# Nine row buffers instead of six, dots spread behind the route selections, eight PSUM banks for the first output, and the second half's products and W computed for two chunks at once

## The chip, the core and the metric

The kernel runs on one core of a Trainium2 chip. The metric is the device time of one execution in microseconds. The kernel before takes 1949.08 us (median of 3 runs, 1948.33 to 1950.69). PE is the matrix engine, DVE the vector engine, ACT the scalar engine, POOL the GpSimd engine, SP the engine that only issues transfers. POOL also issues the indirect transfers that gather rows of a table by index.

## The reference

One layer of a hybrid encoder for 576 frames (512 prompt, 64 sample) of 1024 channels. Three branches (mLSTM, forgetting attention, cross-attention to 256 memory tokens) are merged by gates and projected by `w_out`; then follows a retrieval layer (PEER) and a final norm:

```python
x = x + (g_m * a_m + g_f * a_f + g_c * a_c) @ p['w_out']
x = x + peer_ffn(rmsnorm(x, p['norm_ffn']), p['peer_wq'], p['peer_keys'], p['peer_u'], p['peer_v'])
# peer_block, per token, 8 heads:
s = einsum(tok @ wq, keys)                       # 2 x 128 sub-key scores per head
top_s, top_i = top_k(s, 16)                      # per half
best, j = top_k(all 256 sums, 16); g = softmax(best)
act = gelu(einsum('phkd,pd->phk', u[eidx], tok)) # dots with the chosen rows of u
out = einsum('phk,phkd->pd', g * act, v[eidx])   # weighted sum of the chosen rows of v
```

`u` and `v` have 16384 rows of 1024 numbers. Everything is float32; the kernel reaches float32 accuracy on PE by splitting each operand in two bfloat16 parts (high and low) and doing three products (`w_hi*x_hi`, `w_hi*x_lo`, `w_lo*x_hi`).

## The kernel before

**Stages.** Projections, branches and gates take the first 590 us. The 576 tokens are then split in two sets: B, the first 384 (`TD`), are served densely, A, the other 192, sparsely. The stages in order:

- First output (`w_out`, set A), 8 tiles of 24 matmuls (192 wide), 590 to 614 us. Tile j goes to PSUM bank `j % 2`, so PE waits for DVE to have added tile j-2 into `xT`. ACT and DVE make the high and low part of the scaled `xT` and its squares. Then ACT issues the load of the sub-keys (`keys`), which the first key scores need.
- First query projection (set A), 16 tiles, to 660 us; DVE picks the top 16 of each score row. Then the second output (set B), while DVE selects the routes of set A.
- Second query projection (set B), 16 tiles of 24 matmuls (384 wide), 704 to 788 us. After each tile come the key scores, and DVE selects (`top16`). From the fifth tile on DVE also takes one dot per tile.
- First half of PEER, 788 to 1374 us: 128 chunks of 128 experts. Chunk c: PE multiplies all B tokens by the 128 rows of `u` (24 matmuls), ACT applies gelu and writes the result `hb` to memory (`hd`). In chunks 0 to 47 DVE makes the route selections (`pairs_of`, five of them, the first of which stands ahead, beside the second output). In chunks 48 to 111 ("one-hot phase", 48 steps) DVE builds one-hot matrices for 8 tokens a step, PE multiplies them to the gate matrix G, ACT writes it to `gsb`, of which six of eight blocks go to memory (`gd`).
- Second half of PEER, to 1918 us: for chunk c, DVE multiplies G by the gelu'd `hb` to W (`gated`, one instruction for the six blocks reloaded in `Gb` and one for the two kept in `gsb`), ACT rounds it to `W_hi`, DVE subtracts to `W_lo` (`w_low`), and PE multiplies the 128 rows of `v` by it, into all 8 banks. `load_gh` brings `Gb` and `Hb` for four chunks (a group).
- Final norm, to the end.

**Weights.** All weights come as "units" of 128 x 1024 (512 KB). SP loads unit n into one of 4 raw slots once the low half of unit n-4 is made; ACT rounds it to `w_hi` (one of 8 slots, when PE has used unit n-8), POOL subtracts to `w_lo` (`low_half`, L601), in the second half DVE does (`unit_low`, L1828). SP's queue is in order, and `load_gh` for group g stands in it just ahead of the four units of that group. It waits for `w_mul >= (g-1)*4`, that is until the products of group g-2 are made.

**Set A, sparse.** POOL gathers, for each of 192 columns of chosen experts, 128 rows of `u` (512 KB) into a ring of `RG` = 6 row buffers (`fetch`, L627), DVE takes one dot over each (`dot`, L1699). In the second half it gathers 192 of `v` (`fetch_v`, L660) and DVE adds them up (`combine`, `x_combine`; 1.5 per chunk). Where a fetch stands in POOL's order is a table: `row_chunk(s)` gives the chunk behind whose low half fetch s is issued. Fetch s waits for dot s-6. POOL is in order, so a fetch that waits also holds the low halves behind it.

**Numbers that set the order** (L97 to L130): `RG` = 6, `DOTS_WQ` = 12 dots in the second query projection (tiles 4 to 15), `DOTS_EARLY` = 6 dots behind each of the four remaining route selections, `EARLY_AT` the chunks of their fetches, `DOTS_WAIT` = 24 dots ahead of the one-hot phase, then 2 per one-hot step with 4 extra in the second, and the last 32 behind it. `LAG` = 3: rows are combined three chunks behind the product. `FIRST_W`: which W parts ACT rounds within the last chunks of the first half.

**Per-chunk order on DVE in the second half**: gated(c), unit_low(c+2), w_low(c-1), combine(c-3), and every second time x_combine. `wb`, the product before rounding, has two slots, one per chunk. All of `Gb`, `Hb`, `wb` lie beside the W ring.

## Time and profile before

| what | us |
|---|---|
| median of 3 runs | 1949.08 |
| the profiled execution's own time | 1950.22 |
| its span | 1948.4 |
| PE busy | 1831.7 (94%) |
| DVE busy | 1574.2 (81%) |
| POOL busy | 1044.2 (54%) |
| ACT busy | 866.4 (44%) |
| mean granted clock of PE | 0.982 |

The span is the profiler's stretch from the first to the last event; the execution's own time is 1.8 us more, for what lies around it. Busy shares are means over stages with different limits: PE is below 50 us in every 50 us window of the second half, and of the stretch 950 to 1050 us, while it is full from 1050 to 1300 us. A matmul's 0.33 us in a row overlaps the next; a tile of 24 takes 3.9 us at 384 columns. The ranking of shares on the page says nothing on which wait ends last in a stage; the timelines and the chain do. In the listing of waits, PE waits most for `W_lo` (28.4 us, 48 times), ACT's `w_hi` for `v` units (121.6 us, 58 times), and POOL's low halves for ACT (445.7 us, which costs nothing by itself).

### The profile page before, as it was taken

How to read it: one execution, taken by the hardware profiler on the slowest of the kernel's cores; microseconds unless marked ns; L12 is line 12 of the kernel's file. 1: busy time of each engine (PE TensorE's matmuls, PEld its weight loads, DVE VectorE, ACT ScalarE, POOL GpSimd, SP SyncE). 2: the span in 40 equal slices, each digit the busy share in tenths (PEclk: the TensorE clock that was granted, in tenths of full speed). 3: DMA queues.
4: the chain of work that ended last, by engine and by line, in shares of the span. 5: the costliest groups of instructions: out<-in, count | busy, mean ns of one | idle time of the engine just before them, and what ended most of it. 6: DMA issues, size and time to landing. Idle time of an engine off the chain costs nothing.

```text
span 1948.4 us, 34657 instructions
## 1 busy us (share of the span) xinstructions
PE 1831.7 (94%) x12542; PEld 1201.4 (62%) x12542; DVE 1574.2 (81%) x3131; ACT 866.4 (44%) x1374; POOL 1044.2 (54%) x671
## 2 busy tenths in 40 slices
PE   9999999999997989999969999998999999999995
PEld 7647777777777756566536666664555555555553
DVE  7975566554366679999889999986789999999997
ACT  6444446655445534333336566552333333333331
POOL 3732222222346758677688888888444454455441
PEclk9999999999999989999989999998999999999997
DMA  5722114223355545678899999999999999999993
GB/s 202 221 98 101 44 56 130 91 86 127 121 154 174 174 146 181 208 270 282 293 379 354 414 414 416 415 362 396 376 371 376 377 387 389 387 389 384 386 382 115
DMA packets 178078, 517.62 MB, mean 266 GB/s; under 512 B 19032, under 2 KB 61024, under 8 KB 177448
## 3 DMA queue, kind: packets, MB, share of 16 engines
q1 hardware_dynamic: 85280, 246.22, 35.1%
q0 software_dynamic: 55296, 201.35, 27.7%
q10 hardware_dynamic: 37384, 68.50, 9.7%
q8 instruction: 70, 1.15, 0.2%
q14 instruction: 48, 0.39, 0.1%
HBM read 458.55 MB, written 57.46 MB: 265 GB/s over the span
## 4 chain that ended last, share of the span: by engine, by line
PE 44%; DVE 23%; DMA 18%; issue 7%; ACT 3%; POOL 2%; SPq 1%; ACTq 0%; DVEq 0%; POOLq 0%
PE ps L1938 19%; DMA raw<-in_v_units 15%; PE ps L2057 10%; PE ps L1954 3%; DVE rows L1699 3%; DMA rows<-in_u_rows,rowi 3%; ACT w_hi L725 2%; DVE accS L1848 2%; POOL w_lo L601 2%; PE ps L2440 1%; PE ps L2211 1%; DVE W_lo L1865 1%; PE ps L2393 1%; PE ps L2394 1%; POOL rows L627 1%
## 5 line engine op out<-in xcount | busy, mean ns | idle before, releaser
L601 POOL TENSOR_TENSOR w_lo<-raw,w_hi 128x1024 bf16<-128x1024 f32 x253 | 553.9, 2197 | 486.8 <-ACT w_hi L725 445.7
L725 ACT ACTIVATE w_hi<-raw 128x1024 bf16<-128x1024 f32 x381 | 399.3, 1050 | 298.6 <-DMA raw<-in_v_units 121.6
L660 POOL DMA_INDIRECT rows<-in_v_units,rowi x192 | 267.4, 1393 | 280.5 <-DVE accS L1848 248.8
L2440 PE MATMUL ps<-W_hi,w_hi 128*128 128x384 bf16 x992 | 325.3, 328 | 31.5 <-DVE W_lo L1865 28.4
L1938 PE MATMUL ps<-h_hi,w_hi 128*128 128x384 bf16 x1024 | 338.5, 331 | 16.7 <-ACT hb L1119 16.7
L1938 PE MATMUL ps<-h_lo,w_hi 128*128 128x384 bf16 x1024 | 338.3, 330 | 0.0
L1938 PE MATMUL ps<-h_hi,w_lo 128*128 128x384 bf16 x1024 | 338.1, 330 | 0.0
L2440 PE MATMUL ps<-W_lo,w_hi 128*128 128x384 bf16 x992 | 324.6, 327 | 0.0
L2440 PE MATMUL ps<-W_hi,w_lo 128*128 128x384 bf16 x992 | 324.5, 327 | 0.0
L1699 DVE CUSTOM_DVE_ANT_0 rows<-rows,ps 128x1024 f32<-128x1024 f32 x192 | 227.5, 1214 | 40.2 <-DMA rows<-in_u_rows,rowi 39.1
L627 POOL DMA_INDIRECT rows<-in_u_rows,rowi x192 | 202.0, 1052 | 100.4 <-DVE dots L1699 56.6
L2057 PE MATMUL ps<-act_hi,w_hi 128*128 128x288 bf16 x640 | 183.4, 287 | 0.1
L2057 PE MATMUL ps<-act_lo,w_hi 128*128 128x288 bf16 x640 | 183.4, 287 | 0.0
L2057 PE MATMUL ps<-act_hi,w_lo 128*128 128x288 bf16 x640 | 183.3, 286 | 0.0
L1828 DVE TENSOR_TENSOR w_lo<-raw,w_hi 128x1024 bf16<-128x1024 f32 x124 | 151.1, 1218 | 32.9 <-ACT w_hi L725 32.9
L2440 PEld LDWEIGHTS ps<-W_hi,w_hi 128*128 128x128 bf16 x992 | 97.0, 98 | 120.6 <-DVE W_lo L1865 56.1
L1179 ACT ACTIVATE W_hi<-wb 128x384 bf16<-128x384 f32 x128 | 66.3, 519 | 236.0 <-DVE wb L1879 236.0
L1848 DVE SCALAR_TENSOR_TENSOR accS<-rows,wsp,accS 128x1024 f32<-128x1024 f32 x127 | 162.3, 1278 | 0.1
L1119 ACT ACTIVATE hb<-ps 128x384 f32<-128x384 f32 x128 | 62.6, 489 | 224.0 <-PE ps L1938 185.0
L1938 PEld LDWEIGHTS ps<-h_hi,w_hi 128*128 128x128 bf16 x1024 | 101.2, 99 | 84.1 <-ACT hb L1119 10.6
L1938 PEld LDWEIGHTS ps<-h_hi,w_lo 128*128 128x128 bf16 x1024 | 101.1, 99 | 68.6 <-issue 3.6
L1938 PEld LDWEIGHTS ps<-h_lo,w_hi 128*128 128x128 bf16 x1024 | 101.1, 99 | 64.7 <-issue 3.2
(470 smaller groups left out, 3486.1 us busy)
## 6 DMA issues: line engine op xcount, KB each, us to landing
raw<-in_u_units SPq DMA_DIRECT2D x128, 512.0 KB, 5.7
raw<-in_v_units SPq DMA_DIRECT2D x128, 512.0 KB, 10.6
raw<-in_units SPq DMA_DIRECT2D x123, 512.0 KB, 3.4
hd<-hb ACTq DMA_DIRECT2D x128, 192.0 KB, 5.9
Hb<-hd SPq DMA_DIRECT2D x32, 768.0 KB, 8.0
gd<-gsb ACTq DMA_DIRECT2D x48, 384.0 KB, 8.9
Gb<-gd SPq DMA_DIRECT2D x32, 576.0 KB, 5.9
gz<-stage ACTq DMA_DIRECT2D x24, 288.0 KB, 2.1
```

The costliest lines, as they stand in the source:

```text
L601: pool.tensor_tensor(w_lo[:, k % RING, :], raw[:, k % RAW, :], w_hi[:, k % RING, :], ALU.subtract).then_inc(lo_ready, 1)
L627: pool.indirect_dma_start(out=rows[:, s % RG, :], out_offset=None, in_=a["u_rows"], in_offset=bass.IndirectOffsetOnAxis(ap=rowi[:, s:s + 1 ...
L660: pool.indirect_dma_start(out=rows[:, (ND + n) % RG, :], out_offset=None, in_=table, in_offset=bass.IndirectOffsetOnAxis(ap=index, axis=0))\
L725: act.activation(w_hi[:, k % RING, :], raw[:, k % RAW, :], ACT.Copy).then_inc(hi_ready, 1)
L1119: act.activation(hb[:, k % 2, :], ps[:, k % 2, 0:TD], ACT.Gelu_apprx_tanh).then_inc(gelu_done, 1)
L1179: act.activation(W_hi[:, slot, 0:TD], wb[:, slot % 2, 0:TD], ACT.Copy).then_inc(w_hi_done, 1)
L1699: dve.tensor_tensor_reduce(out=rows[:, s % RG, :], in0=rows[:, s % RG, :], in1=tok, scale=1.0, scalar=0.0, op0=ALU.mult, op1=ALU.add, accu ...
L1828: dve.tensor_tensor(w_lo[:, (U_V + c) % RING, :], raw[:, (U_V + c) % RAW, :], w_hi[:, (U_V + c) % RING, :], ALU.subtract).then_inc(lo_read ...
L1848: dve.scalar_tensor_tensor(out=accS[:, :], in0=row, scalar=wsp[:, s:s + 1], in1=accS[:, :], op0=ALU.mult, op1=ALU.add).then_inc(comb_done, 1)
L1938: last = pe.matmul(ps[:, bank + half, 0:n], w[:, slot, col:col + P], x(k)[:, half * n:(half + 1) * n], start=(k == 0 and w is w_hi and x i ...
L2057: last = pe.matmul(ps[:, 6 + half, 0:HALF], w[:, n % RING, k * P:(k + 1) * P], x[:, k, half * HALF:(half + 1) * HALF], start=(m == 0), sto ...
L2440: ins = pe.matmul(ps[:, d, 0:TD], w[:, slot, d * P:(d + 1) * P], x[:, k, 0:TD], start=(first and w is w_hi and x is W_hi), stop=False)
```

## The change

Five edits.

1. The ring of row buffers has 9 instead of 6. The three new ones lie in the last 12 KB per partition of `xg_lo` and the selections' scratch (TOP is lowered by 3 rows); `xg_lo` is read by PE until the end of the second query projection. So before that only six are filled (`RG_WQ` = 6), through `row_at`, which turns the slot numbers so that fetches 0 to 5 fall on the old six.
2. The table of dots and fetches: 6 dots (every second tile) instead of 12 in the second query projection, 9 instead of 6 behind each of four route selections, 18 instead of 24 ahead of the one-hot phase. The sum up to that phase, 60, is as before. No fetch but the first six stands in the projection; nine stand behind chunk 0, then nine at `EARLY_AT` = 7, 17, 27, 37. Fetch s waits for dot s-9.
3. The first output writes tile j to bank j (8 banks), without waiting for DVE; instead, the first tile of the query projection waits for all eight additions.
4. `keys` is loaded by ACT in step 1 of that output and not after step 7.
5. Second half: `gated`, `w_high` and `w_low` take two chunks each (a pair). `Gb`, `Hb` and `wb` of odd number now lie where the activations `h_hi`, `h_lo` of the first half lie, so `load_gh(1)` and the second pair's product wait until PE has used all of `u` (`unit_used >= U_V`). `LAG` is 2 pairs. Per pair DVE's order is gated(p), unit_low of two units, w_low(p-1), two combines, one x_combine.

```diff
-RG = 6
+RG, RG_WQ = 9, 6
-LAG = 3
+LAG = 2
-FIRST_W = {6: (0,), 7: (1, 2, 3)}
-DOTS_WQ, DOTS_AT = 12, 4
+FIRST_W = {6: (0,), 7: (1,)}
+DOTS_WQ, DOTS_AT = 6, 4
-DOTS_EARLY = 6
-DOTS_WAIT, DOTS_HELD = 24, 4
-EARLY_AT = (8, 16, 25, 33)
+DOTS_EARLY = 9
+DOTS_WAIT, DOTS_HELD = 18, 4
+EARLY_AT = (7, 17, 27, 37)
...
+def row_at(n):
+    return (n + RG - RG_WQ) % RG
...
         W_hi = sb("W_hi", [P, RING, TD], BF16)
         W_lo = sb("W_lo", [P, RING, TD], BF16)
-        wb = sb("wb", [P, 2, TD], F32)
-        Gb = [sb(f"Gb{b}", [P, NBK, GRP, TBLK], F32) for b in range(2)]
-        Hb = [sb(f"Hb{b}", [P, GRP, TD], F32) for b in range(2)]
+        wb = [sb("wb0", [P, 2, TD], F32)]
+        Gb = [sb("Gb0", [P, NBK, GRP, TBLK], F32)]
+        Hb = [sb("Hb0", [P, GRP, TD], F32)]
         assert used[0] <= TOP
+        used[0] = ACT_HI + D * 4
+        Gb.append(sb("Gb1", [P, NBK, GRP, TBLK], F32))
+        Hb.append(sb("Hb1", [P, GRP, TD], F32))
+        wb.append(sb("wb1", [P, 2, TD], F32))
...
+            sp.wait_ge(unit_used, U_V)
             load_gh(1, 1, None)
...
-                x = n - (U_WQ2 + RING + DOTS_AT + 1)
-                if 0 <= x < DOTS_WQ:
-                    fetch(RG + x, (dot_done, x + 1))
...
-                    fetch(s, (dot_done, s - RG + 1))
+                    fetch(s, (dot_done, s - RG + 1) if s >= RG else None)
...
             for j in range(KT):
                 high_unit(U_OUT + j + RING)
+                if j == 1:
+                    act.dma_start(keys[:, :, :], a["keysT"]).then_inc(keys_in, 16)
                 if j:
                     out_high_a(j - 1)
             out_high_a(KT - 1)
-            act.dma_start(keys[:, :, :], a["keysT"]).then_inc(keys_in, 16)
...
-                act.wait_ge(w_mul, c + 1)
-                act.activation(W_hi[:, slot, 0:TD], wb[:, slot % 2, 0:TD], ACT.Copy).then_inc(w_hi_done, 1)
+                act.wait_ge(w_mul, c + 2)
+                act.activation(W_hi[:, slot:slot + 2, :], wb[slot // 2 % 2][:, :, :], ACT.Copy).then_inc(w_hi_done, 2)
...
-                    w_high(i * RING + (k - 2), (k - 2) % RING)
+                    if k % 2:
+                        w_high(i * RING + (k - 3), (k - 3) % RING)
...
-                if 0 <= q - DOTS_AT < DOTS_WQ:
-                    dot(q - DOTS_AT)
+                if q >= DOTS_AT and q % 2 == 0:
+                    dot((q - DOTS_AT) // 2)
...
+                if p == 1:
+                    dve.wait_ge(unit_used, U_V)
...
-            for c in range(NCH + LAG):
-                if c < NCH:
-                    gated(c)
-                if N_VLOW <= c + 2 < NCH:
-                    unit_low(c + 2)
-                if 1 <= c <= NCH:
-                    w_low(c - 1)
-                s = c - LAG
+            for p in range(NCH // 2 + LAG):
+                if 2 * p < NCH:
+                    gated(p)
+                for c in (2 * p + 2, 2 * p + 3):
+                    if N_VLOW <= c < NCH:
+                        unit_low(c)
+                if 1 <= p <= NCH // 2:
+                    w_low(p - 1)
+                i = p - LAG
...
-                if j >= 2:
-                    pe.wait_ge(x2_ready, j - 1)
-                tile(n % RING, lambda k: mg_hi[:, k, mA], lambda k: mg_lo[:, k, mA], j % 2, n=NA, halves=1,
+                tile(n % RING, lambda k: mg_hi[:, k, mA], lambda k: mg_lo[:, k, mA], j, n=NA, halves=1,
                      ready=None if j else 0, split=g_mlo).then_inc(unit_used, 1)
...
-                if q >= 2:
-                    pe.wait_ge(q_evac, q - 1)
+                pe.wait_ge(*((q_evac, q - 1) if q >= 2 else (x2_ready, KT)))
```

POOL's order from the end of the second query projection into the first chunks, before: one fetch (`rows<-in_u_rows`) ahead of each of the projection's last low halves, then three and three around chunk 8.

```order
L627 DMA rows<-in_u_rows,rowi 128x1024
L601 TENSOR_TENSOR w_lo<-raw,w_hi 128x1024
L627 DMA rows<-in_u_rows,rowi 128x1024
L601 TENSOR_TENSOR w_lo<-raw,w_hi 128x1024
L627 DMA rows<-in_u_rows,rowi 128x1024
L601 TENSOR_TENSOR w_lo<-raw,w_hi 128x1024 x8
L627 DMA rows<-in_u_rows,rowi 128x1024 x3
L601 TENSOR_TENSOR w_lo<-raw,w_hi 128x1024
L627 DMA rows<-in_u_rows,rowi 128x1024 x3
```

The same place on POOL now:

```order
L612 TENSOR_TENSOR w_lo<-raw,w_hi 128x1024 x5
L638 DMA rows<-in_u_rows,rowi 128x1024 x9
L612 TENSOR_TENSOR w_lo<-raw,w_hi 128x1024 x7
L638 DMA rows<-in_u_rows,rowi 128x1024 x3
L612 TENSOR_TENSOR w_lo<-raw,w_hi 128x1024
L638 DMA rows<-in_u_rows,rowi 128x1024 x3
L612 TENSOR_TENSOR w_lo<-raw,w_hi 128x1024
L638 DMA rows<-in_u_rows,rowi 128x1024 x3
```

The projection's fetches have moved behind chunk 0, nine in one piece, and each later piece has three times three.

DVE at the start of the second half, before, with what each row waits for (`Gb0`, `Hb0` hold group 0, `Gb1`, `Hb1` group 1):

```order
L1878 TENSOR_TENSOR wb_178<-Hb0_181,Gb0_179 128x288 [waits b_evac,gh_in0,b_prod]
L1879 TENSOR_TENSOR wb_178<-Hb0_181,gsb_154 128x96
L1878 TENSOR_TENSOR wb_178<-Hb0_181,Gb0_179 128x288
L1879 TENSOR_TENSOR wb_178<-Hb0_181,gsb_154 128x96
L1865 TENSOR_TENSOR W_lo_177<-wb_178,W_hi_176 128x384 [waits w_hi_done]
L1878 TENSOR_TENSOR wb_178<-Hb0_181,Gb0_179 128x288 [waits w_lo_done]
L1879 TENSOR_TENSOR wb_178<-Hb0_181,gsb_154 128x96
L1828 TENSOR_TENSOR w_lo_54<-raw_52,w_hi_53 128x1024 [waits lo_ready,hi_ready]
L1865 TENSOR_TENSOR W_lo_177<-wb_178,W_hi_176 128x384 [waits w_hi_done]
```

And now:

```order
L1887 TENSOR_TENSOR wb0_178<-Hb0_180,Gb0_179 128x2x288 [waits b_evac,gh_in0,b_prod]
L1889 TENSOR_TENSOR wb0_178<-Hb0_180,gsb_154 128x2x96
L1887 TENSOR_TENSOR wb1_183<-Hb0_180,Gb0_179 128x2x288 [waits unit_used]
L1889 TENSOR_TENSOR wb1_183<-Hb0_180,gsb_154 128x2x96
L1834 TENSOR_TENSOR w_lo_54<-raw_52,w_hi_53 128x1024 [waits lo_ready,hi_ready]
L1834 TENSOR_TENSOR w_lo_54<-raw_52,w_hi_53 128x1024 [waits hi_ready]
L1872 TENSOR_TENSOR W_lo_177<-wb0_178,W_hi_176 128x768 [waits w_hi_done]
L1887 TENSOR_TENSOR wb0_178<-Hb1_182,Gb1_181 128x2x288 [waits w_lo_done,gh_in1]
L1889 TENSOR_TENSOR wb0_178<-Hb1_182,gsb_154 128x2x96
L1834 TENSOR_TENSOR w_lo_54<-raw_52,w_hi_53 128x1024 [waits hi_ready] x2
```

The first `W_lo` now stands behind the second pair's products, which wait for `unit_used`, and behind two low halves; the third product waits for group 1 (`gh_in1`) where before the fifth did.

## Rows read from the trace of the kernel before

**Rows 1.** The page: busy time by engine.

```profile
PE 1831.7 (94%) x12542; PEld 1201.4 (62%) x12542; DVE 1574.2 (81%) x3131; ACT 866.4 (44%) x1374; POOL 1044.2 (54%) x671
```

**Rows 2.** Windows: PE, PEld, DVE, ACT, POOL busy; granted clock, DMA share, GB/s.

```profile
900.00:950.00 50.00, 48.34 (x298) 28.84 (x296) 49.02 (x122) 19.69 (x29) 34.20 (x23) 1.00 0.75 256
950.00:1000.00 50.00, 40.63 (x245) 23.96 (x246) 38.31 (x61) 13.87 (x20) 42.13 (x34) 0.95 1.01 386
1550.00:1600.00 50.00, 46.90 (x282) 26.72 (x280) 47.01 (x66) 16.92 (x24) 25.00 (x18) 1.00 1.01 384
...
1565.00:1566.50 1.50, 0.99 (x7) 0.39 (x4) 1.40 (x2) 0.48 (x2) 0.00 (x0) 1.00 1.03 407
1571.00:1572.50 1.50, 0.99 (x7) 0.61 (x8) 1.50 (x2) 0.35 (x1) 0.80 (x1) 1.00 0.93 224
```

**Rows 3.** Timelines (start, length, idle before) and chain, first output.

```profile
601.89 0.24 PE L1938 MATMUL ps<-mg_hi,w_hi 128*128 128x192 bf16 x1 [2.27 <-DVE xT L1596]
620.32 0.49 PE L2284 MATMUL ps<-keys,qrA 128*128 128x128 f32 x2 [1.95 <-DMA keys<-in_keysT]
...
613.68 6.59 DMA keys<-in_keysT
```

**Rows 4.** Chain and DVE timeline in the second query projection.

```profile
721.16 3.90 PE ps L1938 x24
725.73 3.90 PE ps L1938 x24
...
786.29 1.22 DVE L1699 CUSTOM_DVE_ANT_0 rows<-rows,ps 128x1024 f32<-128x1024 f32 x1
791.53 1.22 DVE L1699 CUSTOM_DVE_ANT_0 rows<-rows,ps 128x1024 f32<-128x1024 f32 x1
```

**Rows 5.** DVE and POOL timelines from the last route selection on.

```profile
945.45 7.02 DVE L1783 COPY share<-tripA 128x192 f32<-128x192 f32 x1
952.60 1.20 DVE L1699 CUSTOM_DVE_ANT_0 rows<-rows,ps 128x1024 f32<-128x1024 f32 x1
953.74 1.21 DVE L1699 CUSTOM_DVE_ANT_0 rows<-rows,ps 128x1024 f32<-128x1024 f32 x1
992.04 1.22 DVE L1699 CUSTOM_DVE_ANT_0 rows<-rows,ps 128x1024 f32<-128x1024 f32 x1
...
954.08 0.95 POOL L627 DMA_INDIRECT rows<-in_u_rows,rowi  x1 [1.73 <-DVE dots L1699]
959.83 0.95 POOL L627 DMA_INDIRECT rows<-in_u_rows,rowi  x1 [0.16 <-issue]
...
DMA to landing us min/median/max: 4.2/7.6/12.1
```

**Rows 6.** Chain and SP at the turn from first to second half.

```profile
1335.18 15.82 DMA raw<-in_v_units
1352.51 21.93 PE ps L1938 x120
...
1365.08 0.39 SPq L541 DMA_DIRECT2D Gb<-gd  x1
1394.38 0.38 SPq L541 DMA_DIRECT2D Gb<-gd  x1
```

**Rows 7.** Chain, DVE, ACT and SP inside the second half.

```profile
1571.26 9.78 DMA raw<-in_v_units
...
1565.10 1.23 DVE L1828 TENSOR_TENSOR w_lo<-raw,w_hi 128x1024 bf16<-128x1024 f32 x1 [1.49 <-ACT w_hi L725]
...
1564.01 1.06 ACT L725 ACTIVATE w_hi<-raw 128x1024 bf16<-128x1024 f32 x1 [3.21 <-DMA raw<-in_v_units]
1566.64 1.06 ACT L725 ACTIVATE w_hi<-raw 128x1024 bf16<-128x1024 f32 x1 [1.16 <-DMA raw<-in_v_units]
...
1877.30 0.38 SPq L541 DMA_DIRECT2D Gb<-gd  x1
```

**Rows 8.** PE at the end of the second half.

```profile
1911.85 0.48 PE L2459 MATMUL ps<-W_hi,w_hi 128*128 128x384 bf16 x1 [7.47 <-DVE W_lo L1865]
```

69 lines of the change are left out of this document (35 added, 34 removed).

## The prediction

> **What bounds the kernel now.** I read the page first: PE is busy 94% of the span, DVE 81% [rows 1]. PE's missing 6% is what a change in order can win, so I looked for where it lies. In windows of 50 us it lies in two places: 950 to 1000 us, where PE has 40.6 of 50, and evenly through the whole second half, 46.9 of 50 in the window from 1550 [rows 2]. The chain of waits and the timelines then give five places where PE waits.
>
> First, the first output: PE waits 2.27 us for DVE's addition before tile 2, and later 1.95 us for `keys`, a transfer of 6.59 us issued only at 613.68 [rows 3].
>
> Second, the second query projection. Without dots PE does a tile and its key scores in 725.73-721.16 = 4.57 us. With one dot a tile, DVE sets the pace: 791.53-786.29 = 5.24 us [rows 4].
>
> Third, the 24 dots ahead of the one-hot phase. A dot costs 953.74-952.60 = 1.14 us, so 24 would take 27.4 us; they take from 952.60 to 993.2, 40.6 us. The reason is POOL: three fetches and one low half take it 959.83-954.08 = 5.75 us, 1.92 us a row, and the first of these fetches could not be issued before the first of these dots [rows 5]. DMA is full there too, 1.01 and 386 GB/s, while it had 0.75 in the 50 us before [rows 2].
>
> Fourth, the end of the first half. `v` unit 0 is issued at 1335.18, as soon as POOL, between its fetches, has made the low half that frees the raw slot. It takes 15.82 us, ACT and then PE wait for it, and PE's last five chunks of `u` run from 1352.51 to 1374.44 [rows 6].
>
> Fifth, the second half. `Gb` loads are issued at 1394.38 (group 3) and 1877.30 (group 31): 28 groups in 482.9 us, 17.25 us each [rows 6, 7]. PE needs 4x3.90 = 15.6 [rows 4]. The chain closes on itself: load of the group's first `v` unit (9.78 us), its high half, DVE waiting for it (1.49 us) and making its low half, `W_lo`, adds, the next product, and that product releases the next `load_gh`, which stands in SP's queue ahead of the next first unit [rows 7]. But DMA is also near its own limit: 1.01 over 50 us, 1.03 and 407 GB/s at its best, 0.93 and 224 GB/s while the short runs of `Gb` pass [rows 2].
>
> **The change part by part.** Against the span, 1948.4; the execution's own time is 1.8 more, the median of the runs 1949.1, and I carry the difference over to that.
>
> *Keys.* Issued some 20 us earlier, it has long landed. The wait of 1.95 us goes: -2. Next in line are the key scores' own inputs, ready at that time.
>
> *Eight banks.* The 2.27 us go. The first projection tile now waits for all additions before its first matmul instead of running up to its last input; I put 0.5 us on that. Value -2; bounds -2.3-2 (if the smaller waits of DVE for PE close up too) and +2 (a tile of 192 columns, about 2 us, starts late and nothing is won).
>
> *Dots.* The projection has six dots less, 6x1.14 = 6.8 us less on DVE; at (4.10+5.24)/2 = 4.67 us a tile DVE still sets its pace just above PE's 4.57. So both leave it 6.8 us earlier. The four selections have 12 dots more, 13.7 us. The dots ahead of the one-hot phase thus start 6.9 us later, at 959.5. Nine of their rows are already there (9x1.14 = 10.3 us), the other nine are fetched three at a time at POOL's pace from about 960.5 on: issued at 960.5 to 975, landing some 8 us later (the median of such fetches is 7.6 us), the last dot ends at 984.5. Before, the 24 ended at 993.2: -8.7 [rows 5]. PE does not mind: it is through chunk 48 at about 973. Bounds: -14, if `share` (a copy of 192 columns that took 7.02 us beside a train of low halves on POOL [rows 5]) does not meet such a train now, and -2, if a selection's operation meets a new one. A fetch that waits for dots holds POOL's low halves; POOL is 8 chunks (31 us) ahead of PE, and by my sum it is held about 10 us at chunks 7, 17, 27, 37: hidden.
>
> The row on `share` is the place for a rule. The Trainium skill (SBUF — State Buffer, section "SBUF: two separate sides") says that the port pair shared by VectorE and GpSimd is an exclusive lock, held for the whole instruction. The trace agrees: 7.02 us there, against 1.20 us for a dot over 1024 columns [rows 5]. After each held fetch POOL now has a longer train of low halves to catch up on, so the rule speaks against this edit; what it would cost is the third rival.
>
> *End of the first half.* Three rows fewer are left to gather behind the one-hot phase (23, not 26). The low half ahead of `v` unit 0 stands behind as many fetches and the same dot as before, so that unit is issued at the same distance; only its landing has less beside it: five rows behind it instead of eight, 1.5 MB at about 400 GB/s = 3.9 us, of which I take -2.5. Bounds 0 and -5.75 (one whole round of POOL).
>
> More rows in flight could also crowd that unit out. The Trainium skill (DMA: Bandwidth & Descriptors, section "Queues, rings and completion order") has each DMA engine go round-robin between the queues' rows, packet by packet; by that rule a deeper queue of rows takes nothing from SP's queue. No row here shows it, and the sum above doesn't use it.
>
> *Start of the second half.* The second product waits for PE's last use of `u` (1374.4), and the first `W_lo` stands behind it and two low halves: 1374.4+1.0+2.3+0.9 = 1378.6, against 1376.4 when PE started (the three lengths, of two products, two low halves and a double `W_lo`, are estimates from the single ones of about 0.6, 1.2 and 0.5 us). `load_gh(1)` went at 1365.08 and now goes at 1374.4, landing at about 1384, so W for chunks 2 and 3 comes at 1388, 1.5 us after PE wants it. But `load_gh` of group 3 follows at 1390.3, 4.1 us earlier than at 1394.38 [rows 6], since it needs the products of a pair that is made one chunk sooner. At the far end the same shift is paid back: from the last `load_gh` to the last `W_lo` it was 34.4 us and becomes 38.6. Sum 0; bounds -3 and +5.
>
> *The second half.* DVE saves two instructions' start per pair and per product: about 0.1 us a chunk. That alone is worth nothing, DVE waits for units. What counts is the closed chain. `load_gh` of the next group is now released by a product that stands ahead of the low half of the group's first unit, not three chunks' worth behind it; and that unit has four chunks until it is needed instead of three. The latency loop opens, and three limits are left: PE 15.6, DVE about 15.4, and DMA. A group moves 4 units, 6 rows (0.524 MB each), `Hb` 0.786 and `Gb` 0.590 MB: 6.62 MB. At 411 GB/s throughout that is 16.1 us; what the slow stretch of `Gb` loses comes on top (about 1.2 us by its windows), less the moments when DMA idles now. So the period lies between 16.1 and 17.25; I take 16.95, nearer to the upper end because DMA's share is already 1.01 of 1.03. 28x0.3 = -8.4. Bounds 28x1.15 = -32, and +3.
>
> *Tail.* The last product, last `W_lo` and last adds now come in pairs: the wait of 7.47 us before PE's last block [rows 8] grows by about one pair's adds less what comes earlier. +1.5 (0 to +4).
>
> Sum: -2-2-8.7-2.5+0-8.4+1.5 = -22.1. From 1949.1: **1927**.
>
> **Rivals.** *DMA is the limit already.* The loop opens but the period stays 17.25. For it: 1.01 of 1.03 [rows 2]. Against: DVE's wait of 1.49 us every group. Then 1927+8.4 = 1935.5.
>
> *The loop was all.* DMA's slow stretches were waits for single transfers, and overlap now; the period falls to 16.3. 1927-28x0.65 = 1909.
>
> *The lock eats the first half's gain.* Trains of low halves meet the selections, one 7 us block more in one or two of them. The gain of 8.7 shrinks to nothing or turns into +3: 1936 to 1939.
>
> *Pairs are slower.* DVE's two low halves stand together, and the second unit of a group lands 2.6 us after the first (its high half starts at 1566.64, the first's at 1564.01 [rows 7]), while DVE fills only 1.1 us of it. If the longer lead doesn't materialise (because DMA, being full, delivers units just in time), DVE waits 1.5 us more per group and holds `W_lo`, which stands behind. Over 28 groups that is 42 us: 1935.5+42 = 1977. It decides the sign from 13.7/28 = 0.5 us per group on.
>
> **How the numbers follow.** Forecast 0.54, DMA limit 0.16, lock 0.13, loop 0.08, pairs 0.09. The forecast's own range is about 1918 to 1937. The range of 8 in 10 goes from 1913 to 1941: it takes in the DMA and lock cases, leaves out the far end of the loop case and the pairs. Runs of this kernel agree to about 0.1%, so 0.2%, 4 us, is what can be told from no change. Faster by more than that: all but the pairs case and a sliver, 0.89; within 0.2%: 0.03; slower: 0.08.
>
> **What would show it.** Right: no wait for `keys`; dots of the second query projection 9.3 us apart in pairs; the last of the 18 dots near 980 (984.5 less the 4 us won before); `Gb` loads under 17.1 us apart, DVE's wait for the group's first unit gone. Wrong: `Gb` loads 17.25 us apart or more; a wait of DVE before the second of two low halves in every group; new DVE operations of 5 to 7 us in the selections; PE idle for `w_lo` in chunks 8 to 40; PE idle over 5 us after chunk 2 of the second half.

## The result: 12 us faster, by a second half that gained twice the forecast and a first half that gained nothing

The changed kernel takes 1938.87 us (median of 5 runs, 1937.51 to 1942.2), the kernel before 1950.69 (5 runs on the same chip). The ratio is 0.9939, 95% interval 0.9927 to 0.9951: 11.8 us less. The forecast was 22.1 us less. The profiled execution took 1940.44, its span is 1938.6, 9.8 us less than before's 1948.4.

The milestones below are starts of instructions in the two traces.

| milestone | before | after | step's own change | forecast of the step |
|---|---|---|---|---|
| first gelu of the first half | 792.37 | 787.40 | -5.0 | -10.8 |
| last dot ahead of the one-hot phase | 992.04 | 996.39 | +9.3 | -1.9 |
| last gelu of the first half | 1375.73 | 1380.05 | 0.0 | -2.5 |
| `Gb` load of group 3 | 1394.38 | 1398.57 | -0.1 | -4.1 |
| `Gb` load of group 31 | 1877.30 | 1863.66 | -17.8 | -8.4 |
| end of the span | 1948.4 | 1938.6 | +3.8 | +5.7 |

These are one trace of each kernel. The run `singles` below has the changed kernel's code up to the last gelu, and its trace has the first gelu at 783.42, the last dot at 991.10 and the last gelu at 1375.74. So the end of the first half moves by some 4 us with the same code, and that after's last gelu comes 4.3 us later can't be read as a loss. What both traces show is the longer second step: from the first gelu to the last dot it is 209.0 us in the changed kernel and 207.7 in `singles`, 199.7 before.

(The forecast's column: -2-2 for keys and banks and -6.8 for six dots less; then -8.7+6.8; at both ends of the second half the 4.1 and 4.2 us that the prediction sets against each other.)

The rows of after that answer to [rows 6, 7] are the two `Gb` loads, (1863.66-1398.57)/28 = 16.61 us each, and in the steady middle, 1449.49 to 1663.78, 13 groups of 16.48:

```profile
1398.57 0.38 SPq L551 DMA_DIRECT2D Gb<-gd  x1
...
1564.88 0.38 SPq L551 DMA_DIRECT2D Gb<-gd  x1
1581.34 0.38 SPq L551 DMA_DIRECT2D Gb<-gd  x1
...
1863.66 0.38 SPq L551 DMA_DIRECT2D Gb<-gd  x1
```

The windows answer to [rows 2] (columns as there: stretch, length, busy time and count of PE, PE's weight loads, DVE, ACT, POOL, granted clock, DMA share, GB/s). PE has gained in the second half, 48.2 of 50 and not 46.9, with DMA at 401 GB/s and not 384. From 900 to 950 it has lost:

```profile
900.00:950.00 50.00, 45.16 (x274) 26.22 (x272) 48.99 (x113) 16.38 (x22) 31.97 (x21) 1.00 0.79 273
950.00:1000.00 50.00, 41.60 (x249) 24.92 (x249) 42.08 (x76) 17.76 (x27) 38.52 (x31) 0.93 0.86 329
1550.00:1600.00 50.00, 48.23 (x293) 28.07 (x292) 47.91 (x49) 18.00 (x19) 28.01 (x19) 1.00 1.03 401
```

In the route selections DVE has new long operations. One of them, with the first dot of its own batch and of the batches around it, is seen in DVE's timeline of after (start, length, line, operation):

```profile
868.60 1.22 DVE L1705 CUSTOM_DVE_ANT_0 rows<-rows,ps 128x1024 f32<-128x1024 f32 x1
...
890.70 7.00 DVE L1680 TENSOR_SCALAR ab<-bi 128x128 uint32<-128x128 uint32 x1
...
911.36 1.22 DVE L1705 CUSTOM_DVE_ANT_0 rows<-rows,ps 128x1024 f32<-128x1024 f32 x1
...
954.16 1.22 DVE L1705 CUSTOM_DVE_ANT_0 rows<-rows,ps 128x1024 f32<-128x1024 f32 x1
```

A selection with its nine dots takes 911.36-868.60 = 42.8 us. Before, with six dots (3.4 us less), the three took 34.8, 36.5 and 35.3. The operation of 7.00 us on 128x128 numbers takes 0.23 elsewhere. The kernel before had one such `ab` (7.01 us from 916.37), and the `share` of [rows 5]. POOL's timeline at the same place tells why:

```profile
870.11 0.95 POOL L638 DMA_INDIRECT rows<-in_u_rows,rowi  x1 [10.03 <-DVE dots L1705]
...
884.10 0.93 POOL L638 DMA_INDIRECT rows<-in_u_rows,rowi  x1 [0.30 <-issue]
885.05 12.56 POOL L612 TENSOR_TENSOR w_lo<-raw,w_hi 128x1024 bf16<-128x1024 f32 x6
```

POOL waits 10.03 us for the first dot, issues nine fetches, and then makes six low halves in a row to catch up. DVE's operation begins in that row, at 890.70, and ends at 897.70, as the row does (885.05+12.56 = 897.61). Since the fetches start with the dots, the row meets the same place of each selection: three operations `ab` of 7.0 us (from 847.96, 890.70, 933.46), and one `topf` of 6.99 at 804.45.

And the first output, of which PE's row answers to [rows 3]. The 2.27 us before tile 2 are gone, but PE now waits once, for all eight additions, of which the last comes at 613.57 (before 613.30). The profile puts the wait down to POOL, whose low half ended at 613.43; the last addition ended at 613.91:

```profile
614.02 0.32 PE L1950 MATMUL ps<-xg_hi,w_hi 128*128 128x192 bf16 x1 [7.16 <-POOL w_lo L612]
```

The wait in one piece has a price of its own. PE stood still from 606.86 to 614.02, and the granted clock was 0.50 (1.2 GHz) from 609.05 to 619.29; the projection's first matmuls, 192 wide, start 0.16 us apart and not 0.08. The windows of before and after, columns as above:

```profile
614.00:618.00 4.00, 3.78 (x39) 3.23 (x40) 2.15 (x5) 3.52 (x8) 0.71 (x1) 1.00 0.94 343
614.00:618.00 4.00, 3.98 (x26) 3.81 (x26) 2.26 (x5) 2.14 (x4) 0.00 (x0) 0.50 0.42 140
```

### The profile page after: what moved, and what is told of

The parts are those of the page before. It is cut to its first block, busy times and chain, and to the rows that moved or that the text cites. A ratio compares the mean times of both kernels' runs of the same rounds, so it can differ in the third digit from the quotient of the medians.

```text
span 1938.6 us, 34452 instructions
## 1 busy us (share of the span) xinstructions
PE 1825.2 (94%) x12531; PEld 1204.6 (62%) x12542; DVE 1571.7 (81%) x2939; ACT 860.2 (44%) x1310; POOL 1059.0 (55%) x671
## 3 DMA queue, kind: packets, MB, share of 16 engines
q1 hardware_dynamic: 85280, 246.22, 34.9%
## 4 chain that ended last, share of the span: by engine, by line
DMA 23%; issue 23%; PE 20%; DVE 19%; POOL 11%; ACT 3%; POOLq 0%; SPq 0%; ACTq 0%; DVEq 0%
DMA raw<-in_v_units 22%; PE ps L1950 16%; POOL w_lo L612 9%; DVE rows L1705 3%; DVE w_lo L1834 2%; ACT w_hi L730 2%; POOL rows L638 1%; DVE ab L1680 1%; PE ps L2402 1%; PE ps L2403 1%; DMA rows<-in_u_rows,rowi 1%; DVE topf L1668 1%; PE ps L2468 1%; DVE rest L1626 1%; DVE topi L1625 1%
## 5 line engine op out<-in xcount | busy, mean ns | idle before, releaser
L665 POOL DMA_INDIRECT rows<-in_v_units,rowi x192 | 287.3, 1496 | 243.0 <-DVE accS L1854 185.6
L1834 DVE TENSOR_TENSOR w_lo<-raw,w_hi 128x1024 bf16<-128x1024 f32 x124 | 148.7, 1222 | 20.5 <-ACT w_hi L730 20.3
L2449 PEld LDWEIGHTS ps<-W_hi,w_lo 128*128 128x128 bf16 x992 | 97.2, 98 | 64.5 <-issue 0.5
```

What stands on the lines that cost most here:

```text
L665: pool.indirect_dma_start(out=rows[:, row_at(ND + n), :], out_offset=None, in_=table, in_offset=bass.IndirectOffsetOnAxis(ap=index, axis=0))\
L1834: dve.tensor_tensor(w_lo[:, (U_V + c) % RING, :], raw[:, (U_V + c) % RAW, :], w_hi[:, (U_V + c) % RING, :], ALU.subtract).then_inc(lo_read ...
L2449: ins = pe.matmul(ps[:, d, 0:TD], w[:, slot, d * P:(d + 1) * P], x[:, k, 0:TD], start=(first and w is w_hi and x is W_hi), stop=False)
```

## The experiments

The ratios are to the kernel before, run on the same chip in turns; 1% is 19.5 us.

### The second half: which part of the pairs brings the gain

**Pairs alone.** The kernel before with edit 5 only. Six row buffers leave room for the doubled `wb`, so nothing moves.

```diff
-        wb = sb("wb", [P, 2, TD], F32)
+        wb = [sb(f"wb{b}", [P, 2, TD], F32) for b in range(2)]
...
+ gated, w_high, w_low for two chunks each, LAG = 2, as in the change
```

> The kernel before with edit 5 alone (pairs), ring of six rows, table of dots of before; the doubled wb fits beside the W ring, so Gb, Hb and wb all stay there and no wait for the last use of u is added. Theory (the loop was all): the second half's gain is the pairs' alone. Gb loads 16.6 us apart as in after, not 17.25; the start of the second half as before (load of group 3 near 1390 to 1394); time 1950.7-18 = 1933, range 1930 to 1936. Rival (ring): the gain of the second half comes from nine row buffers, which take v's rows out of the way; then the loads stay at 17.25 and the time at 1950. A middle value of period gives the share of each.

Measured: 1931.86, ratio 0.9893 (0.9879 to 0.9908), 21 us less: within the theory's range, 1930 to 1936. Loads 16.48 apart in the steady part (1489.46 to 1654.29 is ten groups). In the traces the time from the last gelu to the end is 551.7 us, before 572.7. The 28 periods bring 14.6 of these 21.0; the load of group 3, 8.1 us behind the last gelu and not 18.65, brings 10.5; and from the load of group 31 to the end it is 75.3 and not 71.1, which takes 4.2 back. This version beats the changed kernel by 7 us by the medians, 9 by the ratios.

**The order of low halves and product turned round.**

```diff
-                if 2 * p < NCH:
-                    gated(p)
                 for c in (2 * p + 2, 2 * p + 3):
                     if N_VLOW <= c < NCH:
                         unit_low(c)
+                if 2 * p < NCH:
+                    gated(p)
```

> As the run before, but on DVE the two low halves of a pair stand ahead of the pair's product and not behind it. All instructions are the same. Theory (closed loop): the product that releases the load of the next group waits again for the first units of the group at hand, as in the kernel before, so the period goes back to 17.2 or above and the time to 1948 or more. Rival (what pairs bring is the instructions saved and work done two chunks at a time): period 16.6, 1933.

Measured: 1934.31, ratio 0.9901 (0.9885 to 0.9917), period still 16.5. The expectation fell. But DVE's and SP's timelines of this run show that the chain is closed all the same, only shorter (the low half that waits is that of the group's second unit):

```profile
1578.13 1.22 DVE L1828 TENSOR_TENSOR w_lo<-raw,w_hi 128x1024 bf16<-128x1024 f32 x1 [0.38 <-ACT w_hi L725]
1579.28 0.75 DVE L1879 TENSOR_TENSOR wb<-Hb,Gb 128x576 f32<-128x576 f32 x1
1579.95 0.35 DVE L1881 TENSOR_TENSOR wb<-Hb,gsb 128x192 f32<-128x192 f32 x1
1580.49 0.38 SPq L541 DMA_DIRECT2D Gb<-gd  x1
```

The next `Gb` load goes at 1580.49, 2.4 us after the start of the low half that waited. In the kernel before it was 1570.03-1565.10 = 4.9 us (the low half is in [rows 7]), because between the two DVE also made a `W_lo` and two additions. SP's row of before:

```profile
1570.03 0.38 SPq L541 DMA_DIRECT2D Gb<-gd  x1
```

So what counts is not whether the product stands behind the low half, but how much stands between. The other part of the circle, from one load to the low half that waits, is 12.7 us in the kernel before, where that is the first unit's (1552.43 to 1565.10), and 13.9 here (1564.18 to 1578.13).

**Low halves one chunk later, single chunks kept.**

```diff
-                if N_VLOW <= c + 2 < NCH:
-                    unit_low(c + 2)
+                if N_VLOW <= c + 1 < NCH:
+                    unit_low(c + 1)
```

> The kernel before with one number changed: DVE's low half behind the product of chunk c is that of unit c+1, not c+2. Single chunks stay. Theory (closed loop): the product that releases the next group's load no longer stands behind that group's first unit; the period falls to 16.6 to 16.9, 28 times 0.35 to 0.65 = 10 to 18 us, time 1933 to 1941. Rival (pairs themselves): 17.25, 1950. Second rival: the low half made one chunk later frees its raw slot later, and units then land late for PE; period over 17.25, slower than before.

Measured: 1933.0, ratio 0.9906 (0.9891 to 0.9921), 18 us less, loads 16.48 apart in the middle. One number brings nearly all that the pairs bring, and all of it in the period: the load of group 3 stands 18.6 us behind the last gelu, as before. Doing two chunks at once isn't what shortened the period.

**The chain made longer on purpose.**

```diff
+ order per pair: unit_low x2, w_low(p - 1), combine x2, x_combine, gated(p)
```

> As pairs, but DVE's order per pair is: two low halves, W_lo of the pair before, the three additions of rows, and last the product. With the low halves ahead of the product (pairs_closed) the period stayed at 16.5, since there only the product itself stood between the low half that waits for a unit and the load it releases, 2.3 us from one to the other; in the kernel before, W_lo and two additions stand there too, 4.9 us. Theory (closed loop, whose length is what stands in it): now 1.15+0.87+3.83+1.03 = 6.9 us stand there, 4.6 more than in pairs_closed, whose loop was just as long as the period; so Gb loads 20 to 21 us apart and 28*4 = 112 to 126 us more, 2040 to 2060. Rival (period is DMA's and has nothing to do with DVE's order): 16.5 and 1932.

Measured: 2066.1, ratio 1.0578 (1.0559 to 1.0596), 113 us more; loads (1904.81-1399.74)/24 = 21.04 apart. The rows:

```profile
1580.60 1.23 DVE L1828 TENSOR_TENSOR w_lo<-raw,w_hi 128x1024 bf16<-128x1024 f32 x1 [0.53 <-ACT w_hi L725]
1581.74 0.95 DVE L1866 TENSOR_TENSOR W_lo<-wb,W_hi 128x768 bf16<-128x768 f32 x1
1582.61 2.60 DVE L1848 SCALAR_TENSOR_TENSOR accS<-rows,wsp,accS 128x1024 f32<-128x1024 f32 x2
1585.24 1.28 DVE L1858 SCALAR_TENSOR_TENSOR accX<-rows,wsp,accX 128x1024 f32<-128x1024 f32 x1
1586.45 0.75 DVE L1879 TENSOR_TENSOR wb<-Hb,Gb 128x576 f32<-128x576 f32 x1
1587.12 0.35 DVE L1881 TENSOR_TENSOR wb<-Hb,gsb 128x192 f32<-128x192 f32 x1
1587.66 0.38 SPq L541 DMA_DIRECT2D Gb<-gd  x1
```

From the low half to the load (1587.66) it is 7.1 us, 4.7 more than in pairs_closed, and the period is 4.6 longer. From the load before (1566.28) to this low half it is 14.3 us. In both kernels whose circle is longer than 16.5 us, this one and the kernel before, the circle is the period.

**Fewer bytes.** Half of each reload of G is left out from group 2 on.

```diff
-                load_gh(g, pg, (g - 1) * GRP)
+                load_gh(g, pg, (g - 1) * GRP, NBK // 2)
```

> As pairs, but from group 2 on a load of Gb brings three of the six blocks (the others keep old numbers: this leaves out half of the reload of G). A group moves 6.33 MB instead of 6.62. Theory (with the loop open, DMA's bytes are the floor: 16.48 us in every kernel whose loop is short): 16.48 less 0.295 MB at 401 GB/s = 15.75, or PE's 15.6 if that is more; 28*0.75 = 21 us, time 1911. Rival (16.48 is still a loop of latencies or DVE's order): 16.3 to 16.48, 1928 to 1932.

Measured: 1910.1, ratio 0.9779 (0.9762 to 0.9796); loads 15.83 apart (1549.56, 1565.39, 1581.21). The window:

```profile
1550.00:1600.00 50.00, 50.00 (x305) 29.06 (x302) 49.57 (x52) 18.67 (x20) 29.21 (x19) 1.00 1.02 400
```

6.33 MB in 15.83 us is 400 GB/s; 6.62 in 16.48 was 402. So with fewer bytes the period falls, and 16.48 is DMA's floor for 6.62 MB. What sets 15.83 is open between two: PE is at its limit as well, 50.00 of 50, so the run can't say how far fewer bytes alone would have taken it.

**The place of the buffers.** Pairs alone, with `Gb`, `Hb` and `wb` of odd number moved as in the change.

```diff
+            sp.wait_ge(unit_used, U_V)
             load_gh(1, 1, None)
...
+                if p == 1:
+                    dve.wait_ge(unit_used, U_V)
```

> As pairs (edit 5 alone, ring of six), but Gb, Hb and wb of odd number lie in the room of the activations, as in the changed kernel, and the second product and the load of group 1 wait for the last use of u. Theory (the place costs the 7 us between pairs and the changed kernel): the load of group 3 comes 18.5 us after the last gelu as in the changed kernel, not 8.1 us as in pairs; from last gelu to the end 558 to 559 us instead of 551.8; time 1931.9+7 = 1939. Rival (the 7 us are lost in the first half, by dots and banks): the load of group 3 may come late, but later groups catch it up, and the time stays at 1932 to 1934.

Measured: 1935.97, ratio 0.9924 (0.9909 to 0.9938), against 0.9893: about 6 us. From the last gelu (1373.28) to the load of group 31 it is 482.1 us here, 483.6 in the changed kernel and 476.5 in pairs. The load of group 3 comes 16.9 us behind the last gelu, in pairs 8.1; of these 8.8 us the later groups catch up only 3, since in the steady part all go at DMA's pace. In the changed kernel DVE's second product shows the wait for the last use of `u`, its third the wait for group 1:

```profile
1380.05 0.76 DVE L1887 TENSOR_TENSOR wb<-Hb,Gb 128x576 f32<-128x576 f32 x1 [17.91 <-PE ps L1950]
...
1390.11 0.76 DVE L1887 TENSOR_TENSOR wb<-Hb,Gb 128x576 f32<-128x576 f32 x1 [5.90 <-DMA Hb<-hd]
```

### The first half

**Edits 1 to 4 without the pairs.** `Gb` and `Hb` of odd number stay moved.

```diff
-LAG = 2
+LAG = 3
... and gated, w_high, w_low as before
```

> The changed kernel without the pairs: edits 1 to 4 alone (nine row buffers, table, banks, keys), single chunks with LAG 3 and the order of before in the second half; Gb and Hb of odd number stay where the changed kernel has them. The run with the pairs alone took 1931.9, 20.4 less than before and 7 less than the changed kernel. Theory (edits 1 to 4 cost those 7, and the parts add up): 1952.2+7 = 1959, range 1955 to 1961, Gb loads 17.25 us apart. Rival (the 7 us are lost only where the two meet, by the buffers moved into the room of the activations and the late load of group 1): 1950 to 1953. Second rival (nine row buffers help the second half too): loads under 17.0 apart, below 1948.

Measured: median 1955.56, ratio 1.0017 (1.0000 to 1.0035), 3 us more; loads 17.33 apart. Nine row buffers do nothing for the second half. The last gelu to the end takes 578.8 us, before 572.7: the moved buffers cost 6.2 with single chunks as well. Less these 6, edits 1 to 4 would bring some 3 us in the first half by the medians, as much as the interval is wide to either side; in the two traces the last gelu stands at 1375.74 and 1375.73, no gain. A selection with nine dots takes 42.3 us here, nearly as in the changed kernel, yet its four selections together have only one operation of 7 us (`topf`, 6.97); the other long ones last 2 to 4.2 us. The value lies below the expected 1959, and the parts don't add up exactly: moved pairs (-15) and these 3 would make -18, and the changed kernel has -12. The first output differs by some 4 us from run to run with the same code (its last addition at 609.87 in the trace of late_fetch below, at 613.57 in after's), and the rest can't be told from that; it stays open. The granted clock differs with it: 0.50 for 10.24 us in after, for 3.41 us in singles and late_fetch. The second query projection starts at 706.21 in after, 702.92 in singles, 701.49 in late_fetch, and at 704.98 before.

**Eight banks and early keys alone.**

```diff
-                if j >= 2:
-                    pe.wait_ge(x2_ready, j - 1)
+ tile j to bank j, keys loaded in step 1, as in the change
```

> The kernel before with edits 3 and 4 alone: eight banks for the first output, keys loaded early. Forecast of the prediction: -4, so 1948.4 against 1952.4. Theory now: the wait of PE before tile 2 goes, but the additions keep their pace (they are 2 us long because they end with POOL's low halves), so PE waits about 7 us once, before the first projection tile, for all eight; only the wait for keys (0 to 1.95 us) is won: 0 to -2, time 1950.5 to 1952.4, and the start of the second projection's first dot within 2 us of before.

Measured: 1951.5, ratio 0.9999 (0.9987 to 1.0011). No gain that these runs can tell: the theory's end of 0. (In this run's trace the granted clock was 0.50 for 6.83 us there, and the second projection starts at 703.39, 1.6 us earlier than before.)

**Fetches where they don't wait.**

```diff
-EARLY_AT = (7, 17, 27, 37)
+EARLY_AT = (12, 21, 31, 38)
...
     if d < 0:
-        return 0
+        return (s - RG_WQ) // 3
```

> The changed kernel with the fetches placed where they don't wait for dots: chunks 12, 21, 31, 38 and not 7, 17, 27, 37, and the first nine three behind each of chunks 0, 1, 2. So POOL isn't held, and no train of 3 to 6 low halves follows. Theory (the lock): the DVE operations of 7 us in the selections go, a selection with its nine dots takes 38.7 us and not 42.75; dot 41 starts near 948 and not 963, dot 59 near 983 and not 996; time 1938.9-10 to -15 = 1924 to 1929. Rival (fetches are the limit): rows now come late for the dots or for the 18 waiting ones, dot 59 stays near 993 to 996, time 1936 to 1939.

Measured: 1939.25, ratio 0.9935 (0.9922 to 0.9948): as the changed kernel, so the rival's time. The long operations moved but didn't go: the selections with nine dots take 41.0, 45.2 and 34.9 us. From the first gelu, dot 41 comes at 170.7 us and not 175.9, but dot 59 at 209.0 us as in the changed kernel. POOL's and then DVE's timeline of this run show one of the new meetings:

```profile
849.51 18.06 POOL L612 TENSOR_TENSOR w_lo<-raw,w_hi 128x1024 bf16<-128x1024 f32 x7
```

```profile
851.04 7.85 DVE L1691 TENSOR_TENSOR eq<-eq 128x2048 bf16<-128x2048 bf16 x3
```

The three additions take 2.41 us in the changed kernel. Here the two engines take turns: DVE needs 7.85, POOL 18.06 for seven low halves of 2.1.

Nine fetches take POOL 17 us with what stands between, though none of them waits here. The row of low halves behind them comes from that, not from the wait alone.

**POOL's low halves cut to 8 columns during the selections.** (Leaves most of `w_lo` of these chunks out.)

```diff
-                pool.tensor_tensor(w_lo[:, k % RING, :], ...
+                w = 8 if isinstance(n, int) and U_PEER + RING <= n < U_PEER + 45 else D
+                pool.tensor_tensor(w_lo[:, k % RING, 0:w], ...
```

> The changed kernel, but POOL's low halves of units of u 8 to 44 make 8 columns and not 1024 (leaves most of w_lo of those chunks out): POOL is hardly busy during the route selections, all else is there. It separates two reasons for the late end of the 18 dots ahead of the one-hot phase. Lock: DVE's operations of 7 us in the selections end with a low half of POOL. POOL's pace: 18 rows, from dot 33 on, are fetched at 1.92 us each, and the last lands 7 us later, 41.5 us after dot 33. Theory (both, one after the other): a selection with nine dots takes 38.7 us and not 42.75, dot 33 starts 12 to 17 us earlier measured from the start of u (166.8 us in the changed kernel), dot 59 still 41 to 42 us behind dot 33; 1938.9-9 to -14 = 1925 to 1930. Rival (lock alone, the 18 dots are DVE's own pace): dot 59 25 us behind dot 33, 1915. Second rival (the long operations aren't POOL's doing): nothing changes, 1939.

Measured: 1917.51, ratio 0.9822 (0.9806 to 0.9838), 35 us less than before, 21 less than the changed kernel. The dots that begin three batches:

```profile
846.37 1.22 DVE L1706 CUSTOM_DVE_ANT_0 rows<-rows,ps 128x1024 f32<-128x1024 f32 x1
...
876.27 1.22 DVE L1706 CUSTOM_DVE_ANT_0 rows<-rows,ps 128x1024 f32<-128x1024 f32 x1
...
906.17 1.22 DVE L1706 CUSTOM_DVE_ANT_0 rows<-rows,ps 128x1024 f32<-128x1024 f32 x1
```

A selection with nine dots takes 29.9 us, not 42.8 and not the 38.7 that I took for the value without long operations. POOL's low halves cost DVE 12.9 us a selection in the changed kernel; before it was some 9 (35.5, the mean of the three, less 29.9-3.4). My expectation had only counted the excess of after over before. In the changed kernel four operations of the selection from 868.60 on make up the whole difference. Beside the `ab` of 7.00 us they are these:

```profile
878.88 2.82 DVE L1668 CAST topf<-topi 128x256 bf16<-128x256 uint32 x1
898.31 2.03 DVE L1683 TENSOR_SCALAR ab<-bi 128x128 uint32<-128x128 uint32 x1
900.85 2.07 DVE L1686 TENSOR_SCALAR ab<-bi 128x128 uint32<-128x128 uint32 x1
```

In lock_off the four take 0.37, 0.23, 0.23 and 0.23: 13.92-1.05 = 12.9 us; no other operation differs by more than 0.2 us. The first dot of the fourth batch starts 48 us earlier (906.17 against 954.16), the last of the 18 only 21 (975.49): from there on other limits hold.

**Low halves in four pieces.** All the work is there; the base is pairs.

```diff
+                m = LOW_PARTS if isinstance(n, int) and U_PEER + RING <= n < U_PEER + 45 else 1
+                for x in range(m):
+                    part = slice(x * D // m, (x + 1) * D // m)
+                    ins = pool.tensor_tensor(w_lo[:, k % RING, part], raw[:, k % RAW, part], w_hi[:, k % RING, part], ALU.subtract)
```

> As pairs, but each of POOL's low halves of the units of u 8 to 44 is made in four instructions of 256 columns and not in one of 1024. All the work is there. With the low halves cut to 8 columns, a selection with nine dots took 29.9 us and not 42.75, so POOL's low halves cost DVE 12.9 us a selection. Theory (DVE is kept out for one POOL instruction at a time and gets in between two): DVE's operations of 2.0 to 2.9 and 7.0 us shrink to 0.5 to 2 us, a selection with six dots takes 29 to 32 us and not 35.3 (the mean of pairs), dot 35 starts 12 to 25 us earlier than 940.3, time 1920 to 1928. Rival (DVE is kept out as long as POOL has an instruction ready): the operations of 7.0 us stay 7.0 long, each low half takes POOL a little longer, time 1932 to 1936.

Measured: 1932.88, ratio 0.9897 (0.9879 to 0.9915), as pairs. The theory fell, the rival was too mild: a selection with six dots takes 38.9 us on average, 3.4 more than in pairs. DVE's and then POOL's row at one place:

```profile
880.83 14.55 DVE L1679 TENSOR_SCALAR ab<-bi 128x128 uint32<-128x128 uint32 x1
```

```profile
875.20 20.10 POOL L605 TENSOR_TENSOR w_lo<-raw,w_hi 128x256 bf16<-128x256 f32 x32
```

The operation ends at 895.38, the row of 32 pieces at 895.30: DVE didn't get in between any two of about 23 pieces. Here it was kept out as long as POOL had the next piece at hand. (At another place of the same run, 844.38, it was let in after 3.9 us, inside a row of pieces.)

**Five low halves from POOL to DVE** in the stretch of the 24 dots; the base is pairs.

```diff
+DL, DL_AT = range(39, 44), 37
...
             for x in range(DOTS_WAIT):
                 dot(EARLY_DONE + x)
+                if x % 3 == 2 and x // 3 + DL_AT in DL:
+ (wait for w_hi; DVE makes w_lo of that unit)
```

> As pairs, but five of POOL's low halves, those of the units for chunks 47 to 51, are made by DVE, one behind each third dot of the 24 ahead of the one-hot phase. Theory (that stretch goes at POOL's pace: three fetches and one low half, 1.92 us a row): the fetches go 5*2.1 = 10.7 us faster, DVE has 5.8 us more to do and becomes the limit, the last of the 24 dots starts near 984 and not 991.7; time 1931.9-5 to -8 = 1924 to 1927. Rival (rows come at DMA's pace, which is full there, 1.00 and 374 GB/s): the fetches are issued earlier but land as late, dot 59 near 990 to 992, time 1931 to 1933. Second rival (DVE's extra work is what counts): later than 992, 1934.

Measured: 1928.43, ratio 0.9891 (0.9875 to 0.9907), against 0.9893 of pairs: no difference that these runs can tell. From dot 35 to dot 59 it is 50.7 us, in pairs 51.4. The rows were issued earlier and landed later, as the DMA view of the window 950 to 1000 shows, first of pairs, then of this run (issues, size, median us to landing):

```profile
DMA packets 5944, 18.71 MB, mean 374 GB/s; under 512 B 656, under 2 KB 1819, under 8 KB 5941
...
rows<-in_u_rows,rowi POOLq DMA_INDIRECT x24, 7.1
```

```profile
DMA packets 6060, 19.16 MB, mean 383 GB/s; under 512 B 671, under 2 KB 1823, under 8 KB 6057
...
rows<-in_u_rows,rowi POOLq DMA_INDIRECT x24, 8.9
```

That is the rival, DMA's pace. POOL's pace and DMA's pace are nearly the same there, so taking the first away shows the second. (The base is pairs. In the changed kernel DMA moves 362 GB/s from 956 to 990, so there the fetches alone may set the pace; no run takes them away from it.)

## Why the prediction was right in sum, and where its steps failed

The time, 1938.87, lies in the range and 12 us above the forecast. Step by step, by the table, the misses are 23.5 us too hopeful (first output and projection 6, selections and dots 11, end of the first half 2.5, start of the second 4) and 11 us too cautious (the period 9, the far end 2). That the sum lies in the range is in part luck. The two largest misses go in opposite directions, each by a rival's mechanism that was given a small chance. The chances treated the rivals as exclusive, but "the loop was all" and "the lock eats the first half's gain" hold for different stages, and both happened.

**Keys and banks, -4: nothing (first_out, 0.9999).** The step failed that counted PE's 2.27 us as won. It named its own bound (+2, "nothing is won") and then took the other. The last addition stands at 613.30 before and 613.57 after, since DVE's operations between the additions (`xg_lo`, `sqA`) take 2.0 to 2.3 us and not 0.35 to 0.4 while POOL makes low halves, and end with them. A wait that is taken from the middle of a stage reappears at its end when the waited-for engine hasn't become faster. The keys' 1.95 us did go from PE (25.00 busy of 25 in 615 to 640, before 23.05), but the granted clock of these 25 us is 0.91 in the changed kernel and 1.00 before, and the timed runs show no gain. In the changed kernel's trace the second projection starts 1.2 us later than before.

**Dots: the last one 12.7 us earlier was the forecast, 4.3 later came** (in `singles` 0.9 earlier). The first part was right: from the start of the second projection to the first gelu it is 81.2 us and not 87.4, 6.2 us less where 6.8 were forecast, and its six dots stand 9.3 us apart (741.17 to 787.89 for five steps). What failed is "the four selections have 12 dots more, 13.7 us", as if nothing else changed in them. They took 4 us more each than that: a selection of nine dots 42.8 us and not 35.3+3.4 = 38.7. The lock rival had the mechanism, with one block more in one or two of them; it was one in each. The second failure is "the other nine are fetched three at a time from about 960.5 on". I let the chain begin where the first nine dots of the 18 free their buffers. It begins one batch earlier: all 18 rows wait for dots 33 to 50, POOL starts at 955.66 (fetch of row 42) and issues the last at 989.14, 1.97 us a row, and its landing 7 us later is dot 59. Nine buffers or six, the chain ahead of the one-hot phase is 18 rows long, since 18 = 24-6. So the ring couldn't shorten it; only an earlier start could, and the start was later (955.66, before 954.08). It was slower, too: before, rows 42 to 59 were issued at 1.84 us each, from 954.08 to 985.35. The run with five low halves less on POOL adds that DMA, at 374 to 383 GB/s there, holds the same pace in pairs.

The prediction also had PE "through chunk 48 at about 973", so that earlier dots would be a gain in full. The gelu of chunk 48 starts at 995.08 before and at 995.36 after, within 3 us of the last dot. In the changed kernel there is a wait on the way that the prediction didn't count. ACT's exponentials of the routes stand in its order ahead of the next gelu, and wait until DVE's selection, now later, is done; so PE stands still for 9.24 us:

```profile
954.16 0.64 ACT L1171 ACTIVATE tripA<-tripA,rA 128x128 f32<-128x128 f32 x2 [9.92 <-DVE tripB L1693]
957.62 0.48 PE L1950 MATMUL ps<-h_hi,w_hi 128*128 128x384 bf16 x1 [9.24 <-ACT hb L1125]
```

Whether PE would have held back earlier dots no run shows by itself: in lock_off, where both come sooner, the last dot (975.49) and the gelu of chunk 48 (975.57) are within 0.1 us of each other.

The Trainium skill (SBUF — State Buffer, "SBUF: two separate sides") has the loser of the shared port pair block for the whole instruction of the other side. The traces agree that POOL's low halves block DVE, but the length is another: 7.00 us beside instructions of 2.1, and 14.55 us beside pieces of 0.63. By the rule, taken one instruction at a time, pieces of 0.63 us would have shortened the blocks; they doubled one. The measurement decides. (The prediction took the 7.02 us of `share` as agreement, but there, too, a row of POOL's instructions of 2.1 us each ran beside it, the last of them ending at 952.35, `share` at 952.48.)

**End of the first half, -2.5: 0.0** from the last waiting dot to the last gelu (383.7 us in both). Within its bounds (0 and -5.75).

**Start of the second half, 0: the gain set against the wait didn't come.** Group 3's load didn't come 4.1 us earlier, it stands 18.5 us behind the last gelu as before (18.65). Measured against pairs without the moved buffers (8.1 us), the place costs about 6 us of time (pairs_moved). The term had these waits, but set a gain against them that only comes where the buffers aren't moved: in pairs that load comes 10.5 us earlier, and the far end takes 4.2 back, as the prediction had it.

**The second half, 17.25 to 16.95: it became 16.6, 16.48 in the steady part.** The step was right that the closed chain was what bound it. What failed is the size of the floor: "nearer to the upper end because DMA's share is already 1.01". The share measures how busy the queues are, not the bytes: at 1.01 it moved 384 GB/s, at 1.03 401. 6.62 MB at 401 GB/s is 16.5. The figure of 407 GB/s at its best stood in the rows; the 1.2 us that I added for the slow stretch of `Gb` weren't there, because other transfers run beside it now. Averaged over groups 8 to 27, the second us after the issue of `Gb` moves 232 GB/s before; in the changed kernel no us of the group moves less than 364.

**Tail, +1.5, with the 4.2 us at the far end: +3.8 for both together.** PE's wait before its last block is 2.39 us, not 7.47. With the start of the second half, forecast +1.6 for all three, it came to +3.7.

**The rival "pairs are slower"** did not come: DVE waits 20.3 us for units in all of the second half, some 0.55 us before the second low half of a pair, and no more than 1.4 at once.

## What to carry to other kernels

Measure a closed chain by what stands on its in-order engine between the wait and the instruction that releases the next transfer, and move that first: one index changed (low half of c+1 for c+2) brought 18 us where the rewrite in pairs brought 21. When buffers are moved to make room for one edit, price the new wait in the stage where they are first used; here it took back 6 us. Here a deeper ring didn't shorten the chain of transfers that had to run after the last stage that holds it back; count the rows that are still to be fetched at that point, and the bytes beside them.

## What the runs showed of the hardware that I had not expected

DVE can be kept out by POOL for the rest of a row of back-to-back instructions, not one: the four operations of 7.0 us in after end with a row of low halves within 0.2 us, and so does the one of 14.55 us with its row of 32 pieces of 0.63 us. It isn't always so: in late_fetch the two engines took turns, and one operation got in between two pieces. What decides it stays open. Cutting the instructions into four made a selection 3.4 us longer. Most of DVE's small operations in the selections (maxima, indices) run on through such a row; it is the operations on `ab`, `topf`, `share` and the bfloat16 tensors that stop. In the changed kernel the stops add up to the whole price of POOL's low halves, 12.9 us a selection.

A DMA share of 1.01 left 4% of bytes a second to be won (384 to 401 GB/s).

DVE's operations between the additions of the first output end with POOL's low halves, and where the last addition falls differs from run to run, by 2 to 4 us for the same code. PE's one wait for it, 7.16 us long, went with a granted clock of 0.50 from 609.05 to 619.29.
